# Inverting the diagonal blocks of a chunked delta rule on VectorE instead of by doubling on TensorE

## The diff under test

- The key products of chunks 1 to 4 are made during the projection of keys and values, and kept in one tensor `U` for all chunks (32 products of 128x128). So are the key norms and the decayed keys, which ACT now writes head by head.
- GpSimd clears the parts of `U` below the diagonal blocks.
- DVE brings all 128 diagonal blocks of 32x32 (4 chunks x 8 heads x 4 blocks) one to a partition, with four transposes of 32x32 squares, inverts them by 31 column steps of two operations each, and brings them back with two transposes.
- Per chunk PE joins blocks: `a5`/`b5` from 32 to 64 rows, `a6`/`b6` from 64 to 128. `a5`/`b5` of chunk n + 1 stand beside chunk n.
- Chunk 0 keeps the doubling.
- The raw ring of weights goes from 10 blocks to 6 and the ring of their rounded parts from 6 to 4; further blocks are loaded into `U`, the decayed keys and the inverses once these are free.

```diff
-RAW = 10
-RING = 6
-MORE_H, MORE_KV, MORE_KTOK, MORE_ATT, MORE_WORK = 8, 2, 2, 3, 4
+RAW = 6
+RING = 4
+MORE = {"h": 8, "kv": 2, "u": 1, "kdec": 1, "xd": 2, "att": 3, "work": 3, "whi": RING}
...
+    lanes = [("gather",)] + [("lane", j) for j in range(SQUARE - 1)]
+    return {4: [("delta", "d", n, g) for n in range(NCH) for g in HEAD_GROUPS],
+            5: stages("k", (0, 1), 0),
+            6: stages("k", (2, 3), 0),
+            7: stages("k", (4,), 0) + [("rho", 0)] + stages("g", (0, 1), 0),
+            8: stages("g", (2, 3), 0) + turns(0, 0, 1),
...
+            15: turns(1, 4, 6) + lanes[1:1 + LANES_BESIDE]}, lanes[1 + LANES_BESIDE:] + [("scatter",)]
+LANES_BESIDE = 5
+COLS_A_LANE = 2.6
...
+def recurrence():
+    order = []
+    for n in range(1, NCH):
+        if n > 1:
+            order += both("v", n, 500)
+            if n == LAST:
+                order += both("q", n, 300) + both("w", n, 300)
+            order += both("s", n, 1200)
+        order += [(900, ("delta", "a6", n, 0)), (900, ("delta", "b6", n, 0))]
+        if n == LAST:
+            order += both("r", n, 300)
+        order += both("p", n, 900)
+        if n < LAST:
+            order += both("a5", n + 1, 1000) + both("t", n, 900) + both("b5", n + 1, 1000)
+    order += both("o", LAST, 4500) + both("f", LAST, 1500)
...
+                for h in range(GH):
+                    at = GH * (n - 1) + h
+                    quarter, half_ = slice(SQUARE * h, SQUARE * (h + 1)), slice(OWN * h, OWN * (h + 1))
+                    if stage_ == "a5":
+                        mm = nc.tensor.matmul(ps[second, bank, quarter], U[first, at, second], X32[first, at, :],
+                                              start=True, stop=True)
+                    elif stage_ == "b5":
+                        mm = nc.tensor.matmul(ps[first, bank, quarter], Y32[second, h, :], XT32[second, at, :],
+                                              start=True, stop=True)
+                    elif stage_ == "a6":
+                        mm = nc.tensor.matmul(ps[lower, bank, half_], U[upper, at, lower], X64[:, h, :],
+                                              start=True, stop=True)
+                    else:
+                        mm = nc.tensor.matmul(ps[upper, bank, half_], Y64[lower, h, :], U[lower, at, lower],
+                                              start=True, stop=True)
...
+                    for j in range(4):
+                        head, src = 4 * g + j, ps[:c, bank, j * P:(j + 1) * P]
+                        if n < LAST:
+                            nc.scalar.activation(kdec[n][:c, g, j, :], src, ACT.Copy, scale=eg[:c, n, 1, head:head + 1])
+                        ins = nc.scalar.activation(key_squares(n, g, j, c), src, ACT.Square,
+                                                   accum_out=kss[:c, n, head:head + 1])
...
+            def gather_lanes():
+                for q in range(P // SQUARE):
+                    step(nc.vector.transpose(lane_n[square(q), :, :],
+                                             U[square(q), :, square(q)].rearrange("p n t -> p t n")))
...
+            def lane_column(j):
+                left, wide = SQUARE - 1 - j, j + 1
+                shape = [P, left, wide]
+                tmp = lane_tmp[:, 0:left * wide].rearrange("p (i r) -> p i r", r=wide)
+                step(nc.vector.tensor_tensor(tmp, lane_n[:, wide:, j:wide].to_broadcast(shape),
+                                             lane_x[:, j:wide, 0:wide].to_broadcast(shape), ALU.mult))
+                below = lane_x[:, wide:, 0:wide]
+                step(nc.vector.tensor_tensor(below, below, tmp, ALU.subtract))
+            def scatter_lanes():
+                step(nc.vector.transpose(X32[:].rearrange("p n t -> p t n"), lane_x[:].rearrange("p i r -> p r i")))
+                tell(nc.vector.transpose(XT32[:].rearrange("p n t -> p t n"), lane_x[:]), scattered, 1)
```

More of the change, by code:

```diff
@@ L132, in delta_order @@
[L132 to L150, removed]
@@ L154, with beside_tiles, stages, turns @@
[L154 to L159, removed]
+    return META if stage[0] in "yz" and int(stage[1:]) == META_LEVELS - 1 else chunk_of(n)[1]
+HEAD_GROUPS = range(2)
+META_TURNS = [(f"{kind}{level}", 0) for level in range(1, META_LEVELS) for kind in "yz"]
+def beside_tiles():
+    def stages(kind, chunks, g):
+        return [("delta", kind, n, g) for n in chunks]
+    def turns(g, first, last):
+        return [("delta", stage, n, g) for stage, n in META_TURNS[first:last]]
+    lanes = [("gather",)] + [("lane", j) for j in range(SQUARE - 1)]
[4 more added lines that the diff above has]
+            8: stages("g", (2, 3), 0) + turns(0, 0, 1),
+            9: stages("g", (4,), 0) + stages("k", (0,), 1) + turns(0, 1, 2),
+            10: stages("k", (1, 2), 1) + turns(0, 2, 3),
+            11: stages("k", (3, 4), 1) + [("rho", 1)] + turns(0, 3, 4),
+            12: stages("g", (0, 1), 1) + turns(0, 4, 6),
+            13: stages("g", (2, 3), 1) + turns(1, 0, 2),
+            14: stages("g", (4,), 1) + turns(1, 2, 4) + lanes[:1],
+            15: turns(1, 4, 6) + lanes[1:1 + LANES_BESIDE]}, lanes[1 + LANES_BESIDE:] + [("scatter",)]
@@ L161, with col_steps @@
 ATT_STEPS = 4
 FOLD_LAG = 2
+def col_steps():
+    steps = []
+    for b in range(B_AKV, B_GROUPS):
+        steps += [("col", b, k) for k in range(KT)] + [("colend", b)]
+    return steps
 def own_steps():
     side = []
-    for b in range(B_AKV, B_GROUPS):
-        side += [(4 * (WKEYS if b < B_GQ else P), ("col", b, k)) for k in range(KT)] + [(0, ("colend", b))]
     att = [("values",)] + [("att", a, s) for a in range(NUNITS) for s in range(ATT_STEPS)]
@@ L173, in own_steps @@
     for n in range(last + 1):
[L174 to L184, removed]
+        for k in range(KT):
+            side.append((860, ("grp", n, k)))
+            if k + 1 == FOLD_LAG and n:
+                side.append((440, ("fold", n - 1)))
+            if n < first and queries:
+                side.append((0, queries.pop(0)))
+            elif first <= n < last and att and (n > first or k >= FOLD_LAG):
+                side.append((400, att.pop(0)))
         side.append((0, ("grpend", n)))
@@ L198, in plan @@
                 todo.append(("kvpart", j, quarter))
-            if j >= BESIDE_FROM and beside:
-                todo.append(("delta", *beside.pop(0)))
+            share = -(-len(extra) // (4 - quarter))
+            todo += extra[:share]
+            extra = extra[share:]
         todo.append(("kv", j))
@@ L205, in plan @@
             todo.append(("decays",))
[L206 to L209, removed]
+    cols = col_steps()
+    early = [("delta", kind, n, g) for kind, n in (("v", 0), ("p", 0), ("t", 0), ("v", 1), ("s", 1)) for g in HEAD_GROUPS]
+    done = 0
+    for at, step in enumerate(cols):
+        todo.append(step)
+        while lanes and done * COLS_A_LANE <= at:
+            todo.append(lanes.pop(0))
+            done += 1
+        if at % 8 == 4 and early:
+            todo.append(early.pop(0))
+    assert not lanes and not early
+    todo += [("delta", kind, 1, g) for kind in ("a5", "b5") for g in HEAD_GROUPS]
+    side, order = own_steps(), recurrence()
     total = sum(cost for cost, _ in side)
-    shares = np.cumsum([(BEHIND if n else BEHIND_META)[stage[0]] for stage, n, g in order])
+    shares = np.cumsum([behind for behind, _ in order])
     spent = 0
-    for m, at in enumerate(order):
-        todo.append(("delta", *at))
+    for m, (_, at) in enumerate(order):
+        todo.append(at)
         while side and spent + side[0][0] <= total * shares[m] / shares[-1]:
@@ L316, in bank_uses @@
     add(5, "decays")
+    turn = 0
     for step in plan():
@@ L320, in bank_uses @@
             stage, n, g = at
-            add(4 + g + 2 * WHICH_BANK[stage[0]], stage, n, g)
+            add(4 + turn % 4, stage, n, g)
+            turn += 1
         elif what == "colend":
@@ L455, in build @@
         at_work = Region(WORK, END)
[L456 to L462, removed]
+        U = at_work("U", [P, NH, P])
+        kdec = {n: at_work(f"kdec{n}", [P, 2, 4, P]) for n in range(1, LAST)}
+        XT32 = at_work("XT32", [P, NH, SQUARE])
@@ L463, in build @@
+        X32 = at_work("X32", [P, NH, SQUARE])
+        TAIL = at_work.at
+        vtok = [at_work(f"vtok{i}", [P, 2, 4, P]) for i in range(2)]
+        vnew = at_work("vnew", [P, 2, 4, P])
         state = at_work("state", [P, GH, P])
         AT = at_work("AT", [P, 2, 4, OWN])
-        tri_la, ksq, qsq, vnew = X, Y, XT, U
-        osq, oraw = Y, X
+        U0 = at_work("U0", [SQUARE, 2, 4, SQUARE])
+        XT0 = at_work("XT0", [SQUARE, 2, 4, SQUARE])
+        X0 = at_work("X0", [SQUARE, 2, 4, SQUARE])
@@ L626, in over_heads, with heads_at, products, chunk_heads @@
             return cst[:c, i, :c].unsqueeze(1).to_broadcast([c, 4, c])
+        def heads_at(n, g):
+            return slice(GH * (n - 1) + 4 * g, GH * (n - 1) + 4 * g + 4)
+        def products(n, g, c):
```

(108 more changed lines are left out.)

271 lines of the change are left out of this document (143 added, 128 removed).

## What the kernel has to compute

```python
decay = jnp.exp(jnp.where(incl, g[..., :, None] - g[..., None, :], -jnp.inf))
kb = kc * bc[..., None]
lmat = jnp.where(strict, jnp.einsum('bhnid,bhnjd->bhnij', kb, kc) * decay, 0.0)
amat = lmat + jnp.eye(CHUNK, dtype=jnp.float32)
rhs = jnp.concatenate([vc * bc[..., None], kb * jnp.exp(g)[..., None]], axis=-1)
sol = lax.linalg.triangular_solve(amat, rhs, left_side=True, lower=True, unit_diagonal=True)
...
def step(s, xs):
    q_i, k_i, u_i, w_i, a_i, gl = xs
    v_new = u_i - jnp.einsum('bhcd,bhde->bhce', w_i, s)
    o = jnp.einsum('bhcd,bhde->bhce', q_i, s) + jnp.einsum('bhij,bhje->bhie', a_i, v_new)
    s = s * gl[..., None, None] + jnp.einsum('bhcd,bhce->bhde', k_i, v_new)
    return s, o
```

## The kernel as it stood

| | |
|---|---|
| time, median of 3 runs | 523.85 us (520.9 to 532.88) |
| profiled execution: slowest core | 523.4 us |
| its page's span | 523.0 us |
| cores | 517.8 to 523.4 us |
| PE busy | 457.0 us (87%) |
| DVE busy | 300.0 us (57%) |
| ACT busy | 124.7 us (24%) |
| GpSimd (POOL) busy | 47.6 us (9%) |
| DMA | 84.69 MB, mean 162 GB/s |
| chain that ended last | PE 58%, DVE 18%, issue 17%, ACT 4% |
| of that, PE by line | L970 22%, L769 18%, L826 8% |

### One profiled run, no edit

How to read it: one execution, slowest core, us unless ns; L and a number is a source line. 1 busy time by engine, 2 the same in 40 slices (tenths; PEclk the granted TensorE clock), 3 DMA queues, 4 the chain that set the end, 5 groups by cost and what they waited for, 6 DMA issues and landing times.

```text
span 523.0 us, 7691 instructions; the slowest of 8 cores (517.8 to 523.4 us)
## 1 busy us (share of the span) xinstructions
PE 457.0 (87%) x3057; PEld 343.5 (66%) x3057; DVE 300.0 (57%) x542; ACT 124.7 (24%) x229; POOL 47.6 (9%) x48
## 2 busy tenths in 40 slices
PE   5388999999997979888997998868997898999994
PEld 1388999989996878878983885635875433433431
DVE  4995656796566677697779564665664622100002
ACT  2305745453243510130030001422111100111100
POOL 1000000030000500050039000300000100000000
PEclk9999979999997889999999798999998988989997
DMA  7941412312132111151059992858322999999970
GB/s 228 273 147 49 133 41 86 115 42 82 41 103 100 40 40 42 38 159 47 2 158 274 331 344 101 266 148 247 105 81 76 290 324 343 318 317 351 332 242 20
DMA packets 24308, 84.69 MB, mean 162 GB/s; under 512 B 2817, under 2 KB 3201, under 8 KB 24273
## 3 DMA queue, kind: packets, MB, share of 16 engines
q1 hardware_dynamic: 24274, 84.21, 51.0%
HBM read 83.68 MB, written 0.26 MB: 161 GB/s over the span
## 4 chain that ended last, share of the span: by engine, by line
PE 58%; DVE 18%; issue 17%; ACT 4%; DMA 1%; POOL 0%; SPq 0%; POOLq 0%; DVEq 0%; ACTq 0%
PE ps L970 22%; PE ps L769 18%; PE ps L826 8%; PE ps L796 3%; PE ps L947 2%; DVE XT L1449 1%; DMA xin<-in_xseq 1%; PE ps L908 1%; DVE XT L1448 1%; DVE state L1512 1%; DVE dec L1459 1%; DVE st L1294 1%; DVE X L1450 1%; DVE low_wst L1357 1%; DVE U L1445 1%
## 5 line engine op out<-in xcount | busy, mean ns | idle before, releaser
L769 PE MATMUL ps<-hT,whi 128*128 128x264 f32 x544 | 108.1, 299 | 5.8 <-DVE hT L1368 3.6
L769 PEld LDWEIGHTS ps<-hT,whi 128*128 128x128 f32 x544 | 88.4, 198 | 7.3 <-DVE low_wst L1357 2.4
L769 PE MATMUL ps<-hT,low_wst 128*128 128x264 f32 x272 | 79.7, 293 | 0.0
L970 PE MATMUL ps<-X,U 128*128 128x128 f32 (+3 forms) x432 | 52.4, 267 | 11.1 <-DVE X L1450 10.2
L970 PEld LDWEIGHTS ps<-X,U 128*128 128x128 f32 (+3 forms) x432 | 46.3, 178 | 19.9 <-issue 18.4
L769 PEld LDWEIGHTS ps<-hT,low_wst 128*128 128x128 f32 x272 | 53.8, 198 | 0.0
L970 PE MATMUL ps<-Y,XT 128*128 128x128 f32 (+1 forms) x352 | 45.0, 280 | 1.7 <-issue 1.6
L970 PEld LDWEIGHTS ps<-Y,XT 128*128 128x128 f32 (+1 forms) x352 | 41.4, 193 | 3.8 <-issue 3.0
L1391 DVE SCALAR_TENSOR_TENSOR cacc<-cbuf,col,cacc 128x528 f32<-128x528 f32 x48 | 36.9, 769 | 1.7
L1357 DVE TENSOR_TENSOR low_wst<-wst,whi 128x1024 fp32r<-128x1024 f32 x29 | 35.2, 1221 | 2.8 <-ACT whi L1088 2.5
L796 PE MATMUL ps<-hT,whi 128*128 128x256 f32 (+1 forms) x96 | 33.9, 366 | 0.9 <-ACT cbuf L1112 0.9
(11 more groups left out here) (265 smaller groups left out, 690.8 us busy)
## 6 DMA issues: line engine op xcount, KB each, us to landing
wst<-in_wstream SPq DMA_DIRECT2D x66, 512.0 KB, 9.2
more_kv<-in_wstream SPq DMA_DIRECT2D x25, 512.0 KB, 9.8
more_h<-in_wstream SPq DMA_DIRECT2D x24, 512.0 KB, 11.1
more_whi<-in_wstream SPq DMA_DIRECT2D x18, 512.0 KB, 17.5
more_work<-in_wstream SPq DMA_DIRECT2D x8, 512.0 KB, 14.0
more_att<-in_wstream SPq DMA_DIRECT2D x6, 512.0 KB, 13.4
more_ktok<-in_wstream SPq DMA_DIRECT2D x4, 512.0 KB, 12.3
xin<-in_xseq SPq DMA_DIRECT2D x3, 512.0 KB, 8.7
```

The lines of the kernel that those rows point to most:

```text
L769: mm = nc.tensor.matmul(dst, w, v[:, k, at:at + n], start=start and m == 0, stop=stop and m == 2)
L970: mm = nc.tensor.matmul(dst, lhs, rhs, start=True, stop=True)
```

## A guess before measuring

TensorE was taken to bound the changed stretch. From 523.85 us, 58 net (82 of doubling less 24 of joins) and 10 of idle come off, 5 and 3 are added: about 464 us, range 446 to 486.

## Measured

New time over old: 0.867, so faster.

The kernel takes 452.2 us (median of 4 runs, 451.62 to 454.36), against 522.85 us for the kernel before (median of 4 runs, 520.9 to 532.88). The ratio is 0.867, with a 95% interval of 0.863 to 0.870. It is 71 us faster.

The account below looks back on a forecast made before the run.

Parts of the forecast that it names:

- TensorE is the limit where the doubling stood: From 180 to 400 us TensorE bounds the stretch, PE busy 14.7 to 20.0 of every 20 us; DVE second.
- The doubling costs 82 us of stages: Four large chunks: 20 stages of 0.89 us plus about 2.7 us of 64x64 stages each, 82 us of PE removed.
- The joins cost PE at most 31, likely 24 us: Added on PE: 384 small records at 0.08 us each, at most 31 us, estimated 24 us.
- Ten us of PE's handovers go too: Of 28 us of PE idle between 180 and 400 us, perhaps 10 go, since fewer handovers remain.
- The lanes fit under about 60 us of column products: Beside column tiles, DVE's 62 operations (at most 26 us) and six transposes (some 8 us) fit under PE's products.
- The moved key products cost in the projection what they free later, and 5 us of idle: Key products moved into the projection cost PE what they free later; fuller DVE and shorter raw ring add 5 us.
- The tail costs 3 us more, since DMA is full there and fewer weights are prefetched: The tail of gates and FFN stays, but loses 3 us because fewer weights are prefetched under full DMA.
- The strongest way to slower: DVE operations and key evictions delay projection and first join, smaller rings starve PE: 80 us idle, about 545 us; slower 0.03.

## Afterwards

### Why the prediction held, and which of its steps did not

The forecast was 464 us (446 to 486), faster with a chance of 0.94; 452.2 us was measured. The main cause of the 71 us is TensorE's time in the doubling of the four large chunks, in stretches that TensorE bounds. It was shown from both sides: with those stages taken out of the kernel before, it took 436.2 us, 87 us less; with 78 us of products that wait for nothing put back into the changed kernel, it took 524.6 us again, though the work of the other engines stayed as it was.

1. *TensorE is the limit where the doubling stood.* Right. Busy time of PE fell by 71.7 us and the span by 73.4 us, while PE's idle time stayed at 64 to 66 us. It stayed only as a sum: it fell by 16 us in the stretch of the own rows, and rose by 11 us in the projection and by 4 us in the tail. Where it stopped being the limit is seen by stretches: PE is the fuller engine in three of the four, DVE in the column stretch (43.9 against 39.3 us of 52). The Trainium skill says in "Perfetto Trace Analysis", section "Optimization Strategy", that a kernel can have several regimes, with another most-contended engine in each; the trace agrees.
2. *The doubling costs 82 us of stages.* The price of 0.89 us a stage is right: 88 such stages, 78 us, cost 72 us on the path when added. The sum was a little high, since the 128 records of 64x64 were put at 83 ns each, from their busy time, where one takes 67 ns in the chain (16 in 1.07 us); with that the sum is 80 us.
3. *The joins cost PE at most 31, likely 24 us.* Mis-sized. On the chain a join of 32 records of 32x32 takes 1.02 us and one of 16 records of 64x64 takes 1.07 us, so a chunk pays 2 x 1.02 + 2 x 1.07 = 4.2 us and four chunks 17 us. A record of 32 columns costs 32 ns and not the 80 ns taken from the 64x64 rows, which was their busy time. The first chunk pays some 6 us more, for which the sum had no term: its joins wait on the chain for ACT's and DVE's copies (240.4 to 244.9 us), and its 64x64 joins take 1.94 and 1.90 us, at a granted clock of 0.50.
4. *Ten us of PE's handovers go too.* Too small, as far as known. Leaving the doubling out of the kernel before saved 87 us where its stages are 80, so 7; but in that run four cores were granted 0.89 to 0.90, and the four with about 0.95, as before, ended at 414.6 to 422.7 us, about 100 us under before, so it is nearer 20 at an equal clock. How much of it is handovers and how much is order was not separated.
5. *The lanes fit under about 60 us of column products.* **This is the step that failed.** Their sizes were right: 62 operations took 21.3 us (at most 26 were forecast), and the six transposes 11.6 us (8 forecast). But the column stretch is only about 38 us long for PE, not 60 (with the column steps left out it ran from 190.4 to 228.2 us, and PE was busy for 34 of them), and DVE has other work there, above all rounding the weights (nine blocks of 1.22 us). The column stretch became the one stretch that DVE bounds, and its chain runs through the lanes. Without the 31 column steps the kernel was 11 us faster, without the gather as well 16 us. The tail took a part back: up to the last chunk's result these two changes gained 14 and 18 us, averaged over the cores. The 60 us is what the durations of the column records add up to in the kernel before (33.9 and 26.8 us on its page); they overlap each other, and counted once they cover 41.5 us.
6. *The moved key products cost in the projection what they free later, and 5 us of idle.* The projection stretch grew by 33 us, most of it moved work; part is DVE's. PE then waits 9.4 us for an operation of DVE that stands behind the four gathering transposes (7.8 us) and 4 us of other work. This wait is not a price by itself: with the gather behind the last turns PE waited 3.3 us there, and the column stretch still ended at the same time (last product at 239.6 us, not 239.5), as DVE did the same work in another order.
7. *The tail costs 3 us more, since DMA is full there and fewer weights are prefetched.* Not so as a sum. From the last chunk's result to the end it took 104 us before and 104 us after on the profiled cores, 100.4 to 103.9 and 99.9 to 103.8 us over all eight. Yet the full queue does cost in the tail: with 21 MB of weights less each core took 97.8 or 97.9 us there. What comes late are the rows of bias and gain, which queue behind weights. On the profiled core PE waited 3.8 us longer behind them than before, out of the 6.0 us between 103.8 and 97.8; what the other 2.2 us are was not traced. Its busy time was 4.1 us shorter, at a granted clock of 0.93 and not 0.90, which hid it. PE's waits for the row statistics that follow, before and after (total, times, longest):

```profile
PE ps L847 <- DVE mv L1317: 2.1, 2, 1.8
```

```profile
PE ps L935 <- DVE mv L1478: 5.9, 2, 4.1
```

   In the stretch of the own rows the weights are not the limit: DMA's share rose there from 0.62 to 0.98, and with a third of the bytes behind the columns left out that stretch took the same 106 us.

The sum as the runs have it: 80 us of stages and some 20 of handovers and order off, 17 for the joins and 16 for the lanes on, so 67 us, or 61 with the first chunk's 6 us, against 71 measured. The 20 rest on four cores of one run, and are the weakest of the four terms; the rest was not traced further. That the forecast of 60 us came near is in part luck, since errors stood against each other: the lanes were taken as free (16 us), while the handovers that go were put 10 us too low, the joins 7 us too high, and 8 us were set aside for the projection and the tail that have no counterpart in this sum.

The strongest way to slower that was named, 80 us of added idle, did not happen: PE's idle time did not grow in sum.

### What to carry to other kernels

Work taken off the fullest engine pays in full only as long as the engine that takes it over stays under it in the very stretch where it lands; add up both engines per stretch, with the work that is already there. Price the room under an engine by the length of its own chain of products, not by the busy time of pipelined records. A long wait of one engine, and a DMA share of 1.00, are reasons to test and no verdict: here moving the cause of a 9.4 us wait gained nothing, and a third fewer bytes behind the columns gained 4 to 5 us. Look at the small transfers in a full queue before the large ones: here a few rows of bias, queued behind weights, made up 3.8 of the 6.0 us that the slowest core lost to the queue.

### What the runs showed of the hardware

- Small float32 products are cheap on TensorE. In the chain a record of a 128x128 product takes 111 ns (8 in 0.89 us), one of 64x64 takes 67 ns (16 in 1.07 us), one of 32x32 takes 32 ns (32 in 1.02 us). The Trainium skill says in "TensorEngine Tiling (Array Packing)", section "Instruction Overhead", that each matmul has about 60 cycles of overhead, so that few columns cost as much as 60. At 2.4 GHz these 60 cycles are 25 ns, an estimate from that page's figure; the shortest record here took 32 ns, so no run here tests it.
- An idle TensorE is paid twice where TensorE is the limit. After its 9.4 us of idle at 171 us the granted clock is 0.50 from 180.7 to 185.4 us, which is 1.2 GHz, the lower of its two levels, and 0.98 behind that. The last 36 records of the projection take 6.74 us in the chain, where 36 took 4.40 us at 102.7 us, at a granted clock of 1.00 (a pair of products 0.64 us, not 0.41, and a weight load 0.33 us, not 0.19). The Trainium skill has this in "TensorE: Matmul & The Clock Gate", section "HAM oscillation — how this bites in real kernels": work that follows an idle gap starts cold. The trace agrees. The timeline of PE while the clock comes back (the same two products take 0.64, then 0.43 us):

```profile
184.78 0.64 PE L857 MATMUL ps<-hT,whi 128*128 128x264 f32 x2
185.22 0.41 PE L857 MATMUL ps<-hT,low_wst 128*128 128x264 f32 x1
185.44 0.43 PE L857 MATMUL ps<-hT,whi 128*128 128x264 f32 x2
```
- The clock also fell without idle: in the kernel before without doubling, four cores, two of each die, were granted 0.89 to 0.90 over the span and 0.81 from 350 to 414 us with PE busy 63 to 64 of 64 us, while the other four had 0.95 to 0.96, and 0.98 to 0.99 from 350 us. The cause is open.
- Transposes of 32x32 squares on DVE do not all cost the same by the element: 256 elements a partition take 0.43 us, 512 take 0.71 us, but the gather's and scatter's 1024 elements, read or written across blocks, 1.9 to 2.0 us each, on 32 partitions as on 128. That the stride makes them slow is likely and was not tested. The forecast from 0.71 us was a third short.
